# Two-layer attention, convolution and expert trunk: products of high and low parts in two gated chunks and two column chunks of the input projection, with a new order of the attention stage

### What is the reference?

```python
for layer in range(2):                       # x: 256 tokens x 1024
    h = rms_norm(x, attn_norm_g[layer])
    z = h @ w_in[layer]                      # 1024 x (512 + 512 + 512 + 6*128 + 24)
    c_val, c_gate, q, k_c, v_c, k_s, v_s, k_w, v_w, g_log = split(z)
    conv_out = conv_module(c_val, c_gate, ...)   # val*sigmoid(gate), 31 causal taps, group norm, silu
    attn_out = nsa_attention(q, k_c, v_c, k_s, v_s, k_w, v_w, g_log, ...)
    x = x + concatenate([conv_out, attn_out]) @ w_out[layer]
    h = rms_norm(x, ffn_norm_g[layer])
    x = x + (swiglu(h) if layer == 0 else moe_swiglu(h))   # top 2 of 8 experts
```

### What was edited?

The gated chunks 1 and 2, and z's chunks c = 1 (keys and values) and c = 0 (queries), become three products of parts. ScalarE makes the high part of the normalised tokens (`attention_high`) and of these weights (`glu_high`, `z_high`), VectorE the low part (`attention_low`, `glu_low`, `z_low`). The gated chunks 0 and 3 and z's c = 2 (last keys and values, gates) remain plain. On TensorE the last gated chunk moves behind one product of c = 2 and both of c = 1; the first group norm of the convolution moves behind the compression. ScalarE takes over the doubling of z, its squares and the scaling of the transposed q and k; GpSimd takes over the weighting of the probabilities (`weighted`). The order of work is new on all four engines, from the gated chunks to the output projection, and so are the PSUM banks. The expert pieces start at another place in the ring, and the split of the first two moves from the routing into the end of the second attention stage.

```diff
+        def chunk_part(at):
+            return w_split[:, at:at + 2 * KD * P].rearrange("p (a k n) -> p a k n", a=2, k=KD)
+
+        glu_hi = {1: chunk_part(2064), 2: chunk_part(4112)}
+        glu_lo = {1: chunk_part(0), 2: chunk_part(6160)}
+        z_hi = [w_split[:, at:at + 4 * BANK].rearrange("p (k n) -> p k n", k=4) for at in (2064, 4112)]
+        z_lo = [w_split[:, at:at + 4 * BANK].rearrange("p (k n) -> p k n", k=4) for at in (0, 6160)]
+        aT_hi, aT_lo = [w_split[:, at:at + KD * S].rearrange("p (k t) -> p k t", k=KD) for at in (8208, 10256)]
...
         def place(t):
-            return (t + (2 if t < BASE else 1)) % RAW
+            return (t + (2 if t < BASE else 4 - BASE)) % RAW
...
-            return {"win": (glu_psum, CC * (l + 1)) if c < 2 else (z_psum, 6 * l + 2 * Z_ORDER.index(c - 2) + 2),
+            return {"win": (glu_psum, CC * (l + 1)) if c < 2 else (z_psum, 6 * l + Z_COUNT[c - 2][1]),
...
+                def weighted(n, kv):
+                    i, b, h0, nh = units[n]
+                    keys = (i + 1) * P
+                    pl.wait_ge(scale_ready, kv_count(l, n, kv))
+                    p3 = probs[n][:, kv, :].rearrange("p (h k) -> p h k", h=nh)
+                    nc.gpsimd.tensor_tensor(p3, p3, pscale[:, n, kv, 0:nh].unsqueeze(2).to_broadcast([P, nh, keys]),
+                                            ALU.mult).then_inc(p_ready, 1)
...
+                norm(2 * l)
+                qk_deviations(0)
+                squares(0)
+                qk_deviations(1)
+                deviations(0)
+                compressed_deviations()
+                weighted(0, 0)
+                weighted(0, 1)
...
+                def z_high(c, part):
+                    if c == 1:
+                        sc.wait_ge(glu_psum, CC * l + 2 + part)
+                    else:
+                        sc.wait_ge(z_psum, 6 * l + Z_COUNT[1][1])
+                    wait_slot(sc, "win", l, 2 + c)
+                    nc.scalar.copy(z_hi[part], view("win", l, 2 + c)[:, 4 * part:4 * part + 4, :]).then_inc(z_hi_ready, 1)
...
+                def attention_high(i, h):
+                    sc.wait_ge(hT_ready, 4 * (2 * l) + 2 * i + h + 1)
+                    part = (slice(None), slice(4 * h, 4 * h + 4), slice(i * P, (i + 1) * P))
+                    nc.scalar.copy(aT_hi[part], hT[part]).then_inc(aT_hi_ready, 1)
+
+                def glu_high(c):
+                    sc.wait_ge(glu_arrived[c // 2], 32 * (l + 1))
+                    for half in range(2):
+                        nc.scalar.copy(glu_hi[c][:, half], view("win", l, half)[:, :, c * P:(c + 1) * P]) \
+                            .then_inc(glu_hi_ready, 1)
...
+                if l > 0:
+                    sc.wait_ge(w_used, BASE)
+                attention_high(0, 0)
+                attention_high(0, 1)
+                attention_high(1, 0)
+                attention_high(1, 1)
+                glu_high(1)
+                glu_high(2)
                 gate_of_glu(0)
+                z_high(1, 0)
                 gate_of_glu(1)
                 gate_of_glu(2)
+                z_high(1, 1)
+                evacuate_z(2, 0)
+                head_gates(0)
+                evacuate_z(1, 0)
+                doubled(0)
+                z_high(0, 0)
+                evacuate_z(1, 1)
+                z_high(0, 1)
+                doubled(1)
+                gate_of_glu(3)
+                evacuate_z(2, 1)
+                head_gates(1)
                 evacuate_z(0, 0)
+                squares_z(0)
                 evacuate_z(0, 1)
...
+                    high_part(BASE + 1, (0, 0))
+                evacuate_o(1)
+                mixed(2)
+                mixed(3)
...
+                def attention_low(i, h):
+                    part = (slice(None), slice(4 * h, 4 * h + 4), slice(i * P, (i + 1) * P))
+                    dv.wait_ge(aT_hi_ready, 4 * l + 2 * i + h + 1)
+                    V.tensor_tensor(aT_lo[part], hT[part], aT_hi[part].bitcast(F32), ALU.subtract) \
+                        .then_inc(aT_lo_ready, 1)
+
+                def z_low(c, part):
+                    dv.wait_ge(z_hi_ready, 4 * l + 2 * (1 - c) + part + 1)
+                    V.tensor_tensor(z_lo[part], view("win", l, 2 + c)[:, 4 * part:4 * part + 4, :],
+                                    z_hi[part].bitcast(F32), ALU.subtract).then_inc(z_lo_ready, 1)
+
+                def glu_low(c):
+                    for half in range(2):
+                        dv.wait_ge(glu_hi_ready, 4 * l + 2 * (c - 1) + half + 1)
+                        V.tensor_tensor(glu_lo[c][:, half], view("win", l, half)[:, :, c * P:(c + 1) * P],
+                                        glu_hi[c][:, half].bitcast(F32), ALU.subtract).then_inc(glu_lo_ready, 1)
...
+                    V.tensor_tensor(sc_, sc_, gv, ALU.mult).then_inc(scale_ready, 1)
...
+                attention_low(0, 0)
+                attention_low(0, 1)
+                attention_low(1, 0)
+                attention_low(1, 1)
+                glu_low(1)
+                glu_low(2)
+                V.memset(blkT[:], 0.0).then_inc(blk_clear, 1)
                 glu(0)
+                z_low(1, 0)
                 glu(1)
-                conv_taps(0, range(8))
+                conv_taps(0, range(0, 2))
                 glu(2)
-                conv_taps(0, range(8, 16))
-                doubled(0)
-                conv_taps(0, range(16, 24))
-                doubled(1)
-                conv_taps(0, range(24, TAPS))
+                conv_taps(0, range(2, 4))
+                z_low(1, 1)
+                conv_taps(0, range(4, 23))
+                z_low(0, 0)
+                conv_taps(0, range(23, 24))
+                z_low(0, 1)
+                conv_taps(0, range(24, 25))
                 glu(3)
-                conv_taps(2, range(5))
-                centred(0)
-                conv_taps(2, range(5, 10))
-                variances(0)
-                conv_taps(2, range(10, 19))
-                square_sums_z(0)
+                conv_taps(0, range(25, 26))
+                conv_taps(2, range(0, 1))
+                conv_taps(0, range(26, 27))
+                conv_taps(2, range(1, 2))
+                conv_taps(0, range(27, 28))
+                conv_taps(2, range(2, 3))
+                conv_taps(0, range(28, 29))
+                conv_taps(2, range(3, 4))
+                conv_taps(0, range(29, 30))
+                conv_taps(2, range(4, 5))
                 blocks(0)
                 blocks(1)
+                conv_taps(0, range(30, 31))
+                square_sums_z(0)
+                conv_taps(2, range(5, 7))
+                centred(0)
+                square_sums_z(1)
+                normalised_z(0)
+                conv_taps(2, range(7, 9))
+                normalised_z(1)
+                conv_taps(2, range(9, 11))
+                variances(0)
+                conv_taps(2, range(11, 15))
                 group_normed(0)
-                normalised_z(0)
-                conv_taps(2, range(19, 21))
-                square_sums_z(1)
-                conv_taps(2, range(21, 24))
-                normalised_z(1)
-                finished_q(0)
-                finished_k(0)
-                conv_taps(2, range(24, 25))
-                finished_k(1)
+                compressed_keys()
...
+                    low_part(BASE, (0, 0))
...
-            low_part(BASE, (0, 0))
...
-            low_part(BASE + 1, (0, 0))
...
-                def z_product(m, i):
-                    c = Z_ORDER[m]
+                def z_product(c, i):
                     if i == 0:
                         wait_slot(pe, "win", l, 2 + c)
-                    w = view("win", l, 2 + c)
-                    product(bank[Z_BANK[m][i]][:, 0:w.shape[2]], lambda k: hT[:, k, i * P:(i + 1) * P],
-                            lambda k: w[:, k, :], range(KD)).then_inc(z_psum, 1)
+                    w, r = view("win", l, 2 + c), slice(i * P, (i + 1) * P)
+                    dst = bank[Z_BANK[c][i]][:, 0:w.shape[2]]
+                    if c == 2:
+                        product(dst, lambda k: hT[:, k, r], lambda k: w[:, k, :], range(KD)).then_inc(z_psum, 1)
+                        return
+                    for part in range(2):
+                        pe.wait_ge(z_lo_ready, 4 * l + 2 * (1 - c) + part + 1)
+                        for k in range(4 * part, 4 * part + 4):
+                            hi, lo = z_hi[part][:, k % 4, :], z_lo[part][:, k % 4, :]
+                            T.matmul(dst, aT_hi[:, k, r], hi, start=(k == 0), stop=False)
+                            T.matmul(dst, aT_hi[:, k, r], lo, start=False, stop=False)
+                            last = T.matmul(dst, aT_lo[:, k, r], hi, start=False, stop=(k == KD - 1))
+                    last.then_inc(z_psum, 1)
 
                 def glu_product(c):
                     if c % 2 == 0:
                         pe.wait_ge(glu_arrived[c // 2], 32 * (l + 1))
+                    if c == 1:
```

(211 more changed lines are left out.)

208 lines of the change are left out of this document (70 added, 138 removed).

### Where does the old version spend its time?

One profiled execution on the slowest core, in us unless ns is written; L12 is line 12 of the kernel. 1 busy time (PEld: TensorE's weight loads), 2 busy tenths in 40 slices (PEclk: granted clock), 3 DMA queues, 4 the chain that ended last, 5 costly groups with the idle time before them and its releaser, 6 DMA issues.

```text
span 1479.1 us, 18623 instructions
## 1 busy us (share of the span) xinstructions
PE 1454.3 (98%) x7252; PEld 1168.8 (79%) x7252; DVE 1176.6 (80%) x1137; ACT 890.7 (60%) x820; POOL 32.5 (2%) x46
## 2 busy tenths in 40 slices
PE   7999999999999999999999999999999999999998
PEld 6664899997654788888888888888888888888886
DVE  3995544545994888998798898889889888889887
ACT  1145443331144677777777777777777777777775
POOL 1011000000010000000000000000000000000000
PEclk9999999999999999999999999999999999999999
DMA  7470765532530999999999999999999999999993
GB/s 243 156 243 0 255 195 183 193 114 89 175 139 2 352 371 377 360 363 355 368 338 368 377 355 366 372 331 363 370 369 363 354 375 329 365 376 367 366 368 132
DMA packets 203850, 426.58 MB, mean 288 GB/s; under 512 B 7410, under 2 KB 48626, under 8 KB 203764
## 3 DMA queue, kind: packets, MB, share of 16 engines
q1 hardware_dynamic: 202448, 424.90, 79.7%
q10 hardware_dynamic: 1316, 0.49, 0.1%
HBM read 424.31 MB, written 1.05 MB: 288 GB/s over the span
## 4 chain that ended last, share of the span: by engine, by line
PE 97%; DVE 1%; DMA 1%; ACT 0%; POOL 0%; issue 0%; ACTq 0%; DVEq 0%
PE bank L1761 14%; PE bank L1763 14%; PE bank L1762 14%; PE bank L1318 9%; PE bank L1783 7%; PE bank L1785 7%; PE bank L1784 7%; PE bank L1496 4%; PE bank L1665 3%; PE bank L1666 3%; PE bank L1667 3%; PE bank L1771 2%; PE bank L1684 1%; PE bank L1682 1%; PE bank L1683 1%; PE bank L1712 1%
## 5 line engine op out<-in xcount | busy, mean ns | idle before, releaser
L852 DVE TENSOR_TENSOR w_split<-ring,w_split 128x2048 fp32r<-128x2048 f32 x369 | 843.7, 2290 | 189.2 <-ACT w_split L545 187.9
L545 ACT CAST w_split<-ring 128x2048 fp32r<-128x2048 f32 x369 | 706.4, 1915 | 294.9 <-PE bank L1763 161.7
L1761 PE MATMUL bank<-w_split,xe_hi 128*128 128x512 f32 x896 | 355.0, 396 | 0.0
L1763 PE MATMUL bank<-w_split,xe_lo 128*128 128x512 f32 x896 | 349.7, 390 | 0.0
L1762 PE MATMUL bank<-w_split,xe_hi 128*128 128x512 f32 x896 | 349.0, 389 | 0.0
L1763 PEld LDWEIGHTS bank<-w_split,xe_lo 128*128 128x128 f32 x896 | 168.1, 188 | 36.3
L1761 PEld LDWEIGHTS bank<-w_split,xe_hi 128*128 128x128 f32 x896 | 168.3, 188 | 35.0 <-DVE w_split L852 1.2
L1762 PEld LDWEIGHTS bank<-w_split,xe_hi 128*128 128x128 f32 x896 | 168.5, 188 | 33.2
L1783 PE MATMUL bank<-w_split,actT_hi 128*128 128x512 f32 x448 | 175.2, 391 | 0.0
L1785 PE MATMUL bank<-w_split,actT_lo 128*128 128x512 f32 x448 | 174.5, 389 | 0.0
L1784 PE MATMUL bank<-w_split,actT_hi 128*128 128x512 f32 x448 | 174.4, 389 | 0.0
(11 more groups left out here) (222 smaller groups left out, 1244.2 us busy)
## 6 DMA issues: line engine op xcount, KB each, us to landing
ring<-in_moe_w SPq DMA_DIRECT2D x336, 1024.0 KB, 5.6
ring<-in_dense_w SPq DMA_DIRECT2D x33, 1024.0 KB, 5.3
ring<-in_w_in SPq DMA_DIRECT2D x8, 1024.0 KB, 10.1
ring<-in_w_in SPq DMA_DIRECT2D x4, 2048.0 KB, 8.5
ring<-in_w_out SPq DMA_DIRECT2D x4, 2048.0 KB, 13.1
ring<-in_cmp_k_w SPq DMA_DIRECT2D x2, 2048.0 KB, 14.0
ring<-in_cmp_v_w SPq DMA_DIRECT2D x2, 2048.0 KB, 20.1
ring<-in_w_in SPq DMA_DIRECT2D x2, 1120.0 KB, 12.6
```

The costliest lines, as they stand in the source:

```text
L545: nc.scalar.copy(split_part(0, t), raw(t)).then_inc(w_hi_ready, 1)
L852: V.tensor_tensor(split_part(1, t), raw(t), split_part(0, t).bitcast(F32), ALU.subtract).then_inc(w_lo_ready, 1)
L1761: T.matmul(dst, xe_hi[:, kk, own], hi[:, k, :], start=(kk == 0), stop=False)
L1763: last = T.matmul(dst, xe_lo[:, kk, own], hi[:, k, :], start=False, stop=(kk == KD - 1))
```

### How fast was the old version?

| quantity | before |
|---|---|
| median of three runs | 1481.18 us (1480.93 to 1481.79) |
| profiled execution, its time / its span | 1480.86 us / 1479.1 us |
| PE, PEld, DVE, ACT, POOL busy | 1454.3, 1168.8, 1176.6, 890.7, 32.5 us |
| the chain that ended last, PE's share | 97% |
| granted clock of TensorE, mean | 0.999 |

### What did the forecast say?

TensorE was taken to bound both attention stages, with VectorE nearly as full between 36 and 81 us. The terms -18 + 16 + 12 + 2 - 2 - 5 gave +5 us: 1486 us, range 1473 to 1497.

### Did it help?

New time over old: 1.0114, so slower.

| | before | after |
|---|---|---|
| median, measured side by side | 1481.49 us (1480.93 to 1486.84, 4 runs) | 1502.41 us (1499.88 to 1504.65, 4 runs) |
| ratio, 95% interval | 1 | 1.0114 (1.0090 to 1.0138) |
| profiled execution, its time / its span | 1480.86 / 1479.1 us | 1504.65 / 1502.9 us |
| TensorE's mean granted clock in that profile | 0.999 | 0.986 |

The account below looks back on a forecast made before the run.

Parts of the forecast that it names:

- later tight waits: Both attention stages, after the first group mean: TensorE held about 2 us more in each layer by tight waits.
- waits that the new order hides: End of the attention stage: waits hidden by the new order return about 5 us.
- the clock: TensorE after the gaps in its work: its clock may fall, costing about 2 us.
- Shorter products: Four z products and two gated chunks on TensorE, made in parts: about 9 us saved a layer, 18 us in all.
- TensorE's standing: Before the queries' product, waiting for its weights' load and split: TensorE stands about 8 us a layer, 16 us in all.
- VectorE, 4 us a layer before the first group mean: VectorE's remaining taps, about 24, and the blocks, behind the weights' split: hold TensorE about 4 us more a layer.
- the routing: Between attention and experts: the splits that leave the routing return about 2 us.

### Why the prediction had the direction right and the size wrong

The forecast was 1486 us, 5 us slower, with 1473 to 1497 as its range; measured were 1502.41 us against 1481.49, a ratio of 1.0114 on record. The forecast named the main cause: the queries' weights cannot be loaded before the last gated chunk is done, and they must then be split. The load goes out about when it did before (56.12 us in layer 0, 56.47 before), but in place of 9 us TensorE has only 3.7 us of other work to cover it, and VectorE's program puts 24 taps and the blocks for the compression behind the split. TensorE then stands 8.7 us and VectorE 12.0 us in layer 0, and 8.5 and 11.8 us in layer 1; before, TensorE had no such wait. With that one chunk moved in front of all of z's products, so that the load goes out 16 us earlier, the ratio fell to 1.0027 (1.0010 to 1.0045).

The step that failed is the account of what stands behind the compression, the product that makes the compressed keys and values. In front of it TensorE takes the first of the convolution's two group means, and behind it, after the scores, the second; each waits for VectorE's taps of the convolution. For all that follows the first group mean the forecast gave 2 us a layer for later tight waits and took 5 us back for waits that the new order hides, a gain of 1 us in all. The profiles show a loss of 12.5 us there, 5.0 in layer 0 and 7.5 in layer 1. The new order leaves 51 of VectorE's taps behind the start of the compression, 26.6 us, where 24 stood before, 10.2 us, and VectorE, not TensorE, sets the pace up to the second group mean. With most of the work of those taps left out, 4.5 us of the 5.0 and 4.1 us of the 7.5 were gone. The first group norm was moved there as well (its two small TensorE groups take 2.1 us, and 0.65 us of waiting, in layer 0). What the rest of layer 1's loss is was not separated.

In front of the two compressions the forecast's terms add up to 8 us lost (18 won; 16, 8 and, for the clock, 2 lost), and the profiles show 8.7 us (5.2 and 3.5). Luck has a part in that, for its terms missed in both directions:

- Shorter products, 18 us won. A product of z in parts is 24 matmuls 0.23 us apart, as forecast. But by the starts of their matmuls the six shortened products of layer 0 took 35.8 us in place of 42.1: 6.3 us won, not 9. The first product behind the wait took 7.3 us at a granted clock of 0.75, the second 5.8 us at 1.00.
- TensorE's standing, 16 us: 17.2 us, right, and for the reason given.
- VectorE, 4 us a layer before the first group mean: TensorE waited 2.9 and 2.6 us. But a wait of TensorE is the wrong measure. Everything from the load to the second group mean goes at VectorE's pace: with 72 transposes in the wait, which held TensorE's clock up, the first group mean still came 16.7 us behind the start of the queries' product; and with the last gated chunk moved, which took 8 us from VectorE's standing, the second still came 52.2 us behind the first. Doing 26 taps in the wait, TensorE's wait as long as ever, brought the ratio down to 1.0068.
- The clock, 2 us. As a cause of its own it falls: the 72 transposes held the clock, and no gain showed (ratio 1.0122), since TensorE only reached VectorE's next wait sooner. With the taps done in the wait, the same transposes shortened the way to the first group mean by 1.4 and 2.3 us.
- The group norm that moved behind the compression took 1.8 us of TensorE's work in layer 0 out of the stretch in front; the forecast had no term for it.

Outside the attention stages, the routing, 2 us won by the forecast, lost 1.5 us. The split of 1.73 us left the chain, but it had covered TensorE's own routing products, so from the router's first product to the first vector operation of the routing it is 5.6 us in place of 5.9; and the last 24 gathers took 5.49 us in place of 4.01. The dense layer and the experts account for the remaining 1.2 us between the profiles.

One part of the change seemed to relieve VectorE and did not: GpSimd's multiplications of the probabilities. The changed kernel's multiplications on GpSimd (first) and the taps on VectorE (second) run side by side here:

```profile
129.37 1.22 POOL L529 TENSOR_TENSOR scratch<-scratch,hn 128x512 f32<-128x512 f32 x1 [5.00 <-DVE hn L1083]
131.22 1.22 POOL L529 TENSOR_TENSOR scratch<-scratch,hn 128x512 f32<-128x512 f32 x1 [0.63 <-DVE hn L1083]
```

```profile
127.56 0.87 DVE L990 SCALAR_TENSOR_TENSOR arena<-arena,par 128x256 f32<-128x256 f32 x2
...
129.21 1.66 DVE L990 SCALAR_TENSOR_TENSOR arena<-arena,par 128x256 f32<-128x256 f32 x2
...
131.06 2.45 DVE L990 SCALAR_TENSOR_TENSOR arena<-arena,par 128x256 f32<-128x256 f32 x4
```

A pair of taps (128x256 each) takes 0.87 us alone and 1.66 us beside a multiplication: VectorE stood until about its end. With the weighting put back on VectorE alone, the kernel took 1503.29 us (ratio 1.0124, against 1.0114), no difference that shows. The Trainium skill, "SBUF — State Buffer", section "SBUF: two separate sides", says that VectorE and GpSimd share a pair of ports by an exclusive lock that a VectorE operation with two SBUF inputs also needs; the trace agrees, with the 0.8 us.

What stays open: no run had the last gated chunk in front of z's products and also less work on VectorE behind the compression, so whether the shorter products then win over the kernel before was not tried. With the chunk in front alone the two compressions began 4.0 and 3.3 us sooner than before, and 5.2 and 6.8 us were lost behind them.

### What carries over to other kernels?

Before moving work in front of a product, ask which buffer that product sets free and which load waits for it: shorter work does not bring the load forward where the buffer's last reader is pushed back by as much as was saved, and a load that goes out on time still comes late where less work is left to cover it. A wait costs every engine whose program order runs through it; count for each what its order puts behind the wait and how long that takes, and not only the idle time of the engine that bounds the stage. And an engine that is faster behind a wait wins only up to the next wait on the slower one.

### What did the runs show of the hardware?

The granted clock behind the wait can be read from single matmuls. After 8.70 us without work TensorE's matmuls of 512 columns began 0.43 us apart, and later 0.23 us apart, which is the step between its two levels, 1.2 and 2.4 GHz (changed kernel, TensorE's timeline):

```profile
70.83 0.63 PE L1468 MATMUL bank<-w_split 128*128 128x512 f32 x1
71.25 0.63 PE L1466 MATMUL bank<-w_split 128*128 128x512 f32 x1
...
73.33 0.39 PE L1467 MATMUL bank<-w_split 128*128 128x512 f32 x1
73.56 0.40 PE L1468 MATMUL bank<-w_split 128*128 128x512 f32 x1
```

Behind the group mean's wait of 2.89 us the compression took 8.42 us, at a mean granted clock of 0.84 from 85.3 to 95.7 us; where VectorE's taps ran in the wait for the weights and TensorE came to the group mean without a wait, it took 7.13 us at 1.00. The same multiplication of 128x512 took 1.04 to 1.22 us on GpSimd and 0.69 us on VectorE, so beside holding VectorE up it is also the slower place.
